# Transposes of the input, K, Q and attention output: by DMA copies issued by SyncE in place of TensorE

**Trace summary.** The page is one execution under the profiler, slowest core; times in us unless marked ns, Lnnn a source line. Parts: engine busy times, 40 slices in busy tenths (PEclk is TensorE's granted clock), DMA queues, the critical chain, the costliest instruction groups (busy, mean ns, idle before and its releaser), DMA issues.

```text
span 1600.9 us, 35400 instructions; the slowest of 8 cores (1594.9 to 1600.9 us)
## 1 busy us (share of the span) xinstructions
PE 1514.9 (95%) x13662; PEld 970.3 (61%) x13904; DVE 581.8 (36%) x1185; ACT 816.1 (51%) x1170; POOL 115.0 (7%) x172
## 2 busy tenths in 40 slices
PE   3899999999999999999999999999999998999997
PEld 1455555676666667666676666766667666444443
DVE  3676668412421333124321243123322333233333
ACT  3555444355566556655666556655565666211111
POOL 1111111000000000000000000000000001000000
PEclk9899999999999999999999999999999999999999
DMA  9844553212110201211031321121003136334433
GB/s 242 198 153 150 140 154 82 34 28 34 35 21 8 47 21 28 44 25 21 8 67 21 61 47 22 27 47 22 21 8 67 21 61 141 115 145 153 158 144 119
DMA packets 27527, 117.84 MB, mean 74 GB/s; under 512 B 3426, under 2 KB 5730, under 8 KB 19042
## 3 DMA queue, kind: packets, MB, share of 16 engines
q1 hardware_dynamic: 17428, 79.86, 14.6%
q0 software_dynamic: 9936, 35.69, 13.8%
HBM read 134.45 MB, written 16.78 MB: 94 GB/s over the span
## 4 chain that ended last, share of the span: by engine, by line
PE 89%; DVE 4%; issue 3%; DMA 2%; ACT 1%; DVEq 0%; ACTq 0%; SPq 0%; POOLq 0%; POOL 0%
PE PS L462 27%; PE PS L495 14%; PE PS L614 14%; PE PS L437 12%; PE PS L482 12%; PE PS L409 6%; DVE OGQ L882 2%; PE PS L389 2%; DMA MIX<-x_own 1%; ACT PG L742 1%; DMA MIX<-gin 1%; PE PS L431 1%; PE PS L424 0%; PE PS L469 0%; DVE GT L919 0%
## 5 line engine op out<-in xcount | busy, mean ns | idle before, releaser
L742 ACT ACTIVATE PG<-PS,SMALL 128x1024 bf16<-128x1024 f32 x512 | 569.7, 1114 | 420.6 <-PE PS L482 417.6
L462 PE MATMUL PS<-HN,WR 128*128 128x512 bf16 x1735 | 441.3, 379 | 3.0
L495 PE MATMUL PS<-V,PG 128*128 128x129 bf16 x4096 | 316.7, 220 | 19.5 <-DVE OGQ L882 15.1
L495 PEld LDWEIGHTS PS<-V,PG 128*128 128x128 bf16 x4096 | 265.7, 97 | 103.9 <-issue 29.9
L437 PEld LDWEIGHTS PS<-WQA,HN 128*128 128x128 bf16 x4096 | 251.4, 98 | 57.1 <-issue 0.5
L462 PEld LDWEIGHTS PS<-HN,WR 128*128 128x128 bf16 x1792 | 170.4, 98 | 186.5
L437 PE MATMUL PS<-WQA,HN 128*128 128x128 bf16 x4096 | 274.2, 220 | 0.0
L614 PE MATMUL PS<-HN,MIX 128*128 128x512 bf16 x752 | 175.0, 379 | 0.8
L482 PE MATMUL PS<-QT,KT 128*128 128x512 bf16 x441 | 137.2, 380 | 5.2 <-DVE QT L864 1.4
L482 PE MATMUL PS<-OGQ,KT 128*128 128x512 bf16 x448 | 138.5, 379 | 3.4
L614 PEld LDWEIGHTS PS<-HN,MIX 128*128 128x128 bf16 x768 | 75.1, 98 | 90.6
(11 more groups left out here) (112 smaller groups left out, 1155.9 us busy)
## 6 DMA issues: line engine op xcount, KB each, us to landing
WR<-wcv POOLq DMA_DIRECT2D x28, 512.0 KB, 6.3
MIX<-x_own SPq DMA_DIRECT2D x11, 1024.0 KB, 8.2
MIX<-x_oth SPq DMA_DIRECT2D x11, 1024.0 KB, 6.1
WQA<-x_own SPq DMA_DIRECT2D x10, 1024.0 KB, 5.9
TAB<-tabq SPq DMA_DIRECT2D x32, 256.0 KB, 4.0
HN<-wout POOLq DMA_DIRECT2D x12, 512.0 KB, 13.3
WR<-x_own SPq DMA_DIRECT2D x6, 1024.0 KB, 6.0
WQA<-x_oth SPq DMA_DIRECT2D x5, 1024.0 KB, 6.1
```

What stands on the lines that cost most here:

```text
L462: ins = pe.matmul(out=PS[:, conv_bank(n), :], lhsT=WC[w_home(wi)][:, kc, :], rhs=HN[:, b, kc, :], start=(kc == 0), stop=(kc == KC - 1))
L495: ins = pe.matmul(out=PS[:, 4 + qt // 2, (qt % 2) * 256:(qt % 2) * 256 + 129], lhsT=PT[e % 3][:, i, qt * 128:(qt + 1) * 128], rhs=V1[:, h ...
L742: act.activation(out=PT[e % 3], in_=PS[:, 2 * (e % 2):2 * (e % 2) + 2, :], func=AF.Exp, bias=NEGB, scale=1.0).then_inc(a_ex, 1)
```

**Timings so far.**

| | before |
|---|---|
| median of 3 runs | 1601.21 us (1600.42 to 1709.25) |
| profiled execution, its own time | 1602.48 us |
| its span, slowest core | 1600.9 us (cores 1594.9 to 1600.9) |
| granted TensorE clock, mean of a core | 0.994 to 0.997 |
| TensorE matmuls busy | 1514.9 us (95%) |
| ScalarE / VectorE busy | 816.1 us (51%) / 581.8 us (36%) |
| chain of waits that ended last | PE 89%, DVE 4%, issue 3%, DMA 2%, ACT 1% |
| SyncE's DMA queue (q1) | 79.86 MB, 14.6% of 16 engines' span |
| GpSimd's DMA queue (q0) | 35.69 MB, 13.8% of 16 engines' span |

**Computes.**

```python
h = x                                                     # (4, 4096, 2048) float32
hn = rmsnorm(h, norm_in)
proj = einsum('bsd,de->bse', hn, w_in)                    # 2048 -> 6656
q, k, v, g_attn, cb, cc, cx, g_conv = split(proj)         # 1024, 256, 256, 1024, 4 x 1024
q, k = rope(rmsnorm(q)) * 128 ** -0.5, rope(rmsnorm(k))   # 8 query heads, 2 kv heads of 128
attn = softmax(q @ k.T) @ v * silu(g_attn)                # bidirectional over 4096 tokens
u = cc * cx
conv = cb * (conv_b + conv3(u, conv_w)) * silu(g_conv)    # depthwise, width 3, centred
h = h + concat(attn, conv) @ w_out
out = rmsnorm(h, norm_final)
```

**Modification.** From the fourth front on (`NPE = 4`), and for every K, Q and output block, SyncE issues a transposing DMA from SBUF to SBUF on its own queue. The consumers wait for the DMA semaphores. The TensorE transposes with their PSUM copies on ScalarE and VectorE stay only for fronts 0 to 3. Two `dma_start_transpose` per pair move K, one each moves a front, a Q block and an output block. SyncE's loads of `x` and of the rotary tables stand between them in program order.

```diff
+            def front_transpose(f):
+                sp.wait_ge(v_hn, f + 1)
+                if f > NOT + 2:
+                    sp.wait_ge(s_kv, f - 2)
+                if f <= NOT:
+                    o = f - 1
+                    dst = HN[:, o // 4, :, (o % 4) * 128:(o % 4 + 1) * 128]
+                else:
+                    dst = HNO[f % 2]
+                sp.dma_start_transpose(out=dst, in_=HNB[f % 2]).then_inc(d_tr[f % 2], 16)
+
+            def k_transpose(p):
+                sp.wait_ge(v_qb, p + 1)
+                for h in range(2):
+                    sp.dma_start_transpose(
+                        out=KT[:, h, p * 256:(p + 1) * 256].rearrange("p (t c) -> p t c", t=2),
+                        in_=QB[:, 2 * h:2 * h + 2, :].rearrange("p t d -> p (t d)")).then_inc(d_kt, 16)
+
+            def q_transpose(k):
+                sp.wait_ge(v_qb, NPAIR + k + 1)
...
+                if k >= 2:
+                    sp.wait_ge(s_qk, NST * (k - 1))
+                sp.dma_start_transpose(out=QT[k % 2].rearrange("p (t c) -> p t c", t=4),
+                                       in_=QB[:, :, :].rearrange("p t d -> p (t d)")).then_inc(d_qt, 16)
+
+            def o_transpose(k):
+                h, qb = divmod(k, NQB)
+                sp.wait_ge(v_og, k + 1)
+                sp.dma_start_transpose(
+                    out=MIX[:, h, qb * 512:(qb + 1) * 512].rearrange("p (t c) -> p t c", t=4),
+                    in_=OGQ[:, 0, :]).then_inc(d_ot, 16)
...
+            for f in range(NPE, NFR):
+                front_transpose(f)
+                if f + 3 < NFR:
+                    load_x(f + 3)
+                if f >= 6 and f % 2 == 0:
+                    k_transpose((f - 6) // 2)
+                    load_tabk((f - 6) // 2 + 2)
             load_tabq(0)
...
+            k_transpose(NPAIR - 2)
+            k_transpose(NPAIR - 1)
+            q_transpose(0)
+            load_tabq(1)
+            for k in range(NBLK):
+                if k > 0:
+                    o_transpose(k - 1)
+                if k + 1 < NBLK:
+                    q_transpose(k + 1)
+                if k + 2 < NBLK:
+                    load_tabq(k + 2)
...
-                pe.wait_ge(a_ht, f + 1)
-                pe.wait_ge(v_ht, f + 1)
+                if f < NPE:
+                    pe.wait_ge(a_ht, f + 1)
+                    pe.wait_ge(v_ht, f + 1)
+                else:
+                    pe.wait_ge(d_tr[f % 2], front_landed(f))
...
                 if s == 0:
-                    pe.wait_ge(v_qt, k + 1)
+                    pe.wait_ge(d_qt, 16 * (k + 1))
...
             for f in range(NFR):
-                if f + 1 < NFR:
...
+                if f + 1 < NPE:
                     front_transposes(f + 1)
                 if f > 0:
                     kv_project(f)
-                if f >= 5 and f % 2 == 1:
-                    pe.wait_ge(v_ht, min(f + 2, NFR))
-                    k_transposes((f - 5) // 2, 5)
...
             pe.wait_ge(v_gate, 1)
+            pe.wait_ge(d_kt, 32 * NPAIR)
             scores(0)
...
-                pe.wait_ge(v_ma, NBLK - NQB + t // 4 + 1)
+                pe.wait_ge(d_ot, 16 * (NBLK - NQB + t // 4 + 1))
...
                 dve.wait_ge(p_pow, f + 1)
-                if f >= 2:
+                if 2 <= f < NPE + 2:
                     dve.wait_ge(s_tr, f - 1)
+                elif f >= NPE + 2:
+                    dve.wait_ge(d_tr[f % 2], front_landed(f - 2))
```

More of the change, by code:

```diff
@@ L28 @@
 NSTEP = NBLK * NST
+NPE = 4
 EPS = 1e-6
@@ L220, in kv_banks, with front_landed @@
         return 2 * (p % 2)
+    def front_landed(f):
+        return 16 * len([g for g in range(NPE, f + 1) if g % 2 == f % 2])
     with contextlib.ExitStack() as es:
@@ L240, in build_program @@
         d_y = [sem("d_y%d" % i) for i in range(3)]
+        d_tr = [sem("d_front_tr0"), sem("d_front_tr1")]
+        d_kt = sem("d_k_tr")
+        d_qt = sem("d_q_tr")
+        d_ot = sem("d_o_tr")
         s_tr = sem("pe_front_tr")
         s_kv = sem("pe_kv")
-        s_kt = sem("pe_k_tr")
         s_conv = [sem("pe_cc"), sem("pe_cx"), sem("pe_cb"), sem("pe_gc")]
@@ L249, in build_program @@
         s_ga = sem("pe_ga")
-        s_qt = sem("pe_q_tr")
         s_qk = sem("pe_qk")
         s_pv = sem("pe_pv")
-        s_ot = sem("pe_o_tr")
         s_op = sem("pe_out")
@@ L259, in build_program @@
         a_v = sem("act_v")
-        a_kt = sem("act_kt")
         a_cc = sem("act_cc")
@@ L274, in build_program @@
         v_qb = sem("dve_qk_rope")
-        v_qt = sem("dve_qt")
         v_gate = sem("dve_gate")
         v_og = sem("dve_og")
-        v_ma = sem("dve_mix_a")
         v_cx = sem("dve_cx")
@@ L319, in load_x @@
                 sp.dma_start(out=x_buf(f)[0:n, :], in_=src).then_inc(done, 16)
+            def front_transpose(f):
[16 more added lines that the diff above has]
+                sp.wait_ge(v_qb, NPAIR + k + 1)
+                if k == 0:
+                    sp.wait_ge(v_const, 1)
+                if k >= 2:
[8 more added lines that the diff above has]
+                    in_=OGQ[:, 0, :]).then_inc(d_ot, 16)
             def load_tabk(p):
@@ L343, in _ @@
                 sp.dma_start(out=dst, in_=src).then_inc(d_const, 16)
[L344 to L353, removed]
-            load_tabq(0)
[L355 to L358, removed]
+            load_x(4)
+            load_tabk(0)
+            load_x(5)
+            load_x(6)
+            load_tabk(1)
+            for f in range(NPE, NFR):
[5 more added lines that the diff above has]
+                    load_tabk((f - 6) // 2 + 2)
+            load_tabq(0)
+            k_transpose(NPAIR - 2)
[9 more added lines that the diff above has]
+                    load_tabq(k + 2)
+                if k == NBLK - 2:
+                    sp.wait_ge(s_ga, NBLK)
+                    load_xo(1)
             sp.wait_ge(s_conv[GC], 32)
@@ L362, in _ @@
             sp.dma_start(out=GFIN, in_=gfin_d).then_inc(d_gfin, 16)
+            o_transpose(NBLK - 1)
             sp.wait_ge(v_og, NBLK)
@@ L411, in kv_project @@
                 ins.then_inc(s_kv, 1)
[L413 to L432, removed]
             def token_major(w, k, bank, half):
@@ L501, in fill @@
                 n0 = SLOT0[k]
-                bank, other = seg_bank(k, seg), seg_bank(k, seg + 1)
+                bank = seg_bank(k, seg)
                 if seg == 0:
@@ L507, in fill @@
                             wait_halo_read(pe, HALO_IN[k - 1])
-                    if half == 4 and k > 0:
-                        wait_conv_read(pe, n0 - 1)
-                        o_transposes(k - 1, other)
                     q_project(k + 1, bank, half)
@@ L513, in fill @@
                     if half == 0:
[L514 to L517, removed]
+                        wait_conv_read(pe, n0 - 1)
                     conv_project(n0, range(2 * half, 2 * half + 2))
@@ L525, in fill @@
                         wait_conv_read(pe, n0)
-                    if half == 4:
-                        pe.wait_ge(v_gate, k + 2)
-                        q_transposes(k + 1, other)
                     conv_project(n0 + 1, range(2 * half, 2 * half + 2))
@@ L531, in fill @@
                     if half == 0:
-                        pe.wait_ge(v_qt, k + 2)
+                        pe.wait_ge(v_gate, k + 2)
                     if half == 4 and k in HALO_IN:
                         wait_conv_read(pe, n0 + 1)
-                        conv_halo(HALO_IN[k], other, 0)
+                        conv_halo(HALO_IN[k], seg_bank(k, seg + 1), 0)
                     conv_project(n0 + 2, range(2 * half, 2 * half + 2))
@@ L562, in _ @@
                 if f in S1_HALO:
-                    pe.wait_ge(a_ht, f + 2)
+                    pe.wait_ge(a_ht, NPE)
+                    if S1_HALO[f] > 0:
+                        pe.wait_ge(v_halo, S1_HALO[f])
                     conv_halo(4 * S1_HALO[f] + CC, 4, 0)
                     conv_halo(4 * S1_HALO[f] + CX, 4, 2)
+            pe.wait_ge(v_halo, len(S1_HALO))
             for half in range(8):
                 q_project(0, 4, half)
-            pe.wait_ge(a_kt, NPAIR - 2)
-            k_transposes(NPAIR - 2, 5)
             wait_conv_read(pe, N1 - 4)
@@ L575, in _ @@
                 gate_project(0, 1, half)
-            pe.wait_ge(a_kt, NPAIR - 1)
-            k_transposes(NPAIR - 1, 5)
             wait_conv_read(pe, N1 - 3)
             conv_project(N1 - 1, range(KC))
-            pe.wait_ge(v_qn, NPAIR + 1)
-            q_transposes(0, 4)
             pe.wait_ge(v_gate, 1)
+            pe.wait_ge(d_kt, 32 * NPAIR)
             scores(0)
@@ L594, in _ @@
                         fill(k, *divmod(hq, 8))
-                    if k == NBLK - 1 and s == 2:
-                        wait_conv_read(pe, NCONV - 2)
-                        o_transposes(k - 1, seg_bank(k, 0))
                     values(e)
@@ L605, in _ @@
                     pe.wait_ge(v_og, NBLK)
-                    pe.wait_ge(v_ma, NBLK)
                 else:
```

(24 more changed lines are left out.)

**Effect.** Run time went down by 0.86%.

| | before | after |
|---|---|---|
| median | 1601.74 us (16 runs) | 1591.9 us (16 runs; lowest 1577.97) |
| ratio of the times | | 0.9914, 95% interval 0.9887 to 0.9942 |
| profiled execution: its time, span of the slowest core | 1602.48, 1600.9 us | 1589.83, 1588.3 us |
| spans of its eight cores | 1594.9 to 1600.9 us | 1565.4 to 1588.3 us |

The change is 0.9% faster, within the 2% band, where 2.2% was forecast. The eight cores, 6 us apart before, now end 23 us apart, and the slowest counts. The page of the kernel after, for its slowest core (core 3): busy times, the granted clock in 40 slices of 40 us with the DMA lines, and the queues.

The account below looks back on a forecast made before the run. TensorE was taken to bound the kernel wherever the change acts. From 1601 us, 44 us of transposes leave and 9 us come back (4 at the hand-over, 5 for late transfers): 1566 us, range 1550 to 1690.

Parts of the forecast that it names:

- the price of a front's transfer: On SyncE's queue, 512 KB per front costs 1.6 us of the DMA engines, beside 3.2 us for its input.
- its slower case: Transposing moves small pieces: 8 us per front, TensorE waits 3.5 us in each of 29, near 1665 us; slower 0.35.
- the landing: A front's transfer lands in 6.2 us like the input's, hidden because normalised input is ready over one front ahead.
- transfers that come late: While weights load, late transfers give back 5 us.
- the sum: 1601 us before, minus 44 us of transposes, plus 9 us given back, makes 1566 us.
- The TensorE time taken away: Transposes removed: 29 fronts 25.8 us, 16 K sets 3.7 us, 32 each for Q and output 14.7 us; 44 us.
- the hand-over: Before the attention's first scores, the last K and first Q must land; exposed, it gives back 4 us.
- VectorE and ScalarE did not become the limit: Their PSUM copies go with the transposes, but neither engine is the limit, so no gain was counted.

Follow-up runs that it names:

- the five other kernels: Q and output alone 1584.9, 1586.4 us; fronts from 12 on 1573.4; fronts by plain copy 1558.63; half of the input 1569.2; fronts 4 to 11 alone 1589.97.

**Why the gain came out at under half of the forecast.**

The forecast was 1566 us, 2.2% faster; the kernel came out 0.9% faster. The main cause of the measured outcome: a transposing transfer is over twice as dear for the DMA engines as a plain one, and in the first stage they have no time to spare. With the fronts moved by plain copies of the same size, everything else as in the change, the kernel took 1558.6 us, ratio 0.9722, against 1591.9 us and 0.9914 with transposing ones, and the attention's first score matmuls started at 278.6 us in place of 306.6 (medians of the eight cores).

**The step that failed** is the price of a front's transfer. It was put at 1.6 us of the DMA engines for 512 KB, from the 325 GB/s at which plain loads moved. In the first stage the queue that carried the fronts ran at 240 GB/s, and at 326 with plain copies in their place, which makes 3.4 us per front by an estimate; in the attention, with little beside them, transposes of 128 KB took 1.05 us each, 125 GB/s, also by an estimate. They move in packets of some 250 bytes; that this is the reason was not tested. The Trainium skill, page "Advanced Engine Details and Errata", section "X-Bar Transpose (TRN2)", has transposing DMAs as fast as regular ones, at 350 to 400 GB/s; these runs show 125 with little beside them, so the measurement decides.

**What followed from it.** From 120 to 230 us core 1 spent 96.5 us of SyncE's queue on 14 fronts, 6.9 us each with input, K and tables, and 1.1 us more of GpSimd's queue on weights, against 6.9 us of TensorE for two projections (the forecast had 7.5). The forecast saw such a bind as its slower case, at 8 us a transfer and 1665 us; the price came between, and so did the time. The claim that the landing, taken as 6.2 us, stays hidden held for most late fronts (7.2 us at the median on the slowest core) and failed early: up to 17.1 us on that core, while weights and input fill the engines. For transfers that come late in that time the sum gave 5 us; before 120 us TensorE waited 16 to 30 us for fronts, by core, and 6 to 10 us with plain copies. With only fronts 4 to 11 moved by DMA, the first scores came 13 us later than the removed TensorE time would give; with only fronts 12 to 32, 8 us later.

**What held.** The TensorE time taken away was right. In the attention, core 1's matmul busy time fell from 1035.68 to 1020.93 us, 14.8 us, against 14.3 by 62 sets of 0.23. With the plain copies the first scores came at 278.6 us where the removed transposes and the hand-over give 277.0. VectorE and ScalarE did not become the limit: in the chain of waits that ended last TensorE has 88%, VectorE 3% and ScalarE 1%. The hand-over to the attention was oversized: TensorE now waits 4.0 us for the first Q, but before it waited 1.2 and 1.4 us around Q's transposes, so it costs 1.0 us where the sum gave 4.

**What the sum missed on the good side.** The attention of core 1 became 25 us shorter, not 14.7. TensorE's waits from 305 to 1369 us of the kernel before name most of the rest:

```profile
PE PS L495 <- DVE OGQ L882: 15.1, 28, 1.7
PE PS L431 <- DVE U L924: 9.2, 8, 1.6
```

The output's transposes (L431) needed a PSUM bank that VectorE still read for the convolution, and waited 9.2 us for it; the wait left with them, while that on L495 stayed (14.4 us). With Q and output alone moved to DMA, first scores stayed at 305.7 us and the kernel took 1584.9 and 1586.4 us, less than the median of the whole change. So some 10 us of the net gain, which is about 14 us by the ratio, came from waits that the forecast did not see; that much is luck.

**What the sum had no term for.** In the profiled execution cores 2 and 3 ran at a clock of 0.81 through much of the first stage, which is below TensorE's upper level of 2.4 GHz and above the lower of 1.2; their mean clock was 0.973. Half of the change's executions (7 of 14, this one among them) had at least one pair of cores with a mean of 0.971 to 0.975; only the profiled one has a trace that shows where. Those took 1589.4 to 1598.2 us, the other seven 1578.0 to 1592.0, with medians of 1593.7 and 1579.6. The cores of the profiled execution, and a stretch of core 3 (granted clock third from the end):

```profile
core 1: 1565.4 us, clock 0.990
core 2: 1582.4 us, clock 0.973
core 3: 1588.3 us, clock 0.973
core 4: 1585.1 us, clock 0.988
```

```profile
200.00:220.00 20.00, 20.00 (x77) 8.27 (x76) 12.45 (x22) 6.77 (x16) 2.68 (x4) 0.81 0.95 201
```

Cores 2 and 3 had sat idle twice for some 5 us or more before 85 us and then ran matmuls without a gap, at 0.81 between the pauses and after them; cores 4 to 7 had such pauses too and were back at 1.00 after them. In 14 executions of the five other kernels no core's mean was below 0.988. So among these executions this lower clock was seen with the whole change alone, and by the two medians goes with some 14 us; what sets it off stays open. By the second median the change without it stands near 1580 us, 14 us above the forecast of 1566, and with the fronts as plain copies the kernel stood at 1558.6. So the clock is a part of the miss, and the price of the transfer is there without it.

**What to carry to other kernels.**

Price a transposing DMA by a transposing DMA, not by the loads beside it: here it took over twice the engines' time for the same bytes, and that time is what a stage has to have free. Moving work off the bounding engine pays where the receiving one idles: the same kind of transfer gave 23 to 25 us in the attention, at a DMA share of 0.2, and nothing, by the median of the first scores, in a stage that already loaded its input at 0.45 and its weights at 0.9. With the eight fronts that fall into the loading of the weights kept on TensorE and the rest moved, the kernel took 1573.4 us, ratio 0.9813, the fastest here with the reference's output. On eight cores count the slowest one, since a stage near its limit spreads them: here from 6 to 23 us, in part by the lower clock on two of them.

**What the runs showed of the hardware.**

- SyncE is held while it issues a transpose: medians of 3.9 and 4.6 us for the two kinds of fronts on the slowest core, up to 12.3 us there and 20.8 us on core 4 when the engines are full, 1.2 us for an output block in the attention, against 0.5 us for a plain load of 1 MB.
- The granted clock fell to 0.81 on two cores of a die of four, from about 60 to 220 us but for a pause near 80 us, with matmuls of 512 columns starting 262 ns apart, while the die's other two ran mostly at 1.00. The Trainium skill, page "TensorE: Matmul & The Clock Gate", Part 1, tells of such a third state at 13/16 of the clock for a whole die; the trace shows the value, on half of a die; in another execution all four cores of a die had a mean of 0.973 to 0.974.
- After pauses of TensorE the clock came back at half: core 4, idle from 76 to 91 us, had 0.74 in the first 5 us of it, 0.50 in the other ten and 0.56 in the next 5 us, with matmuls again, then 1.00.
